# First weight unit of the gate issued among the levels and the chain of the last WKV call

## The edit

TensorE gets a function that issues a given number of the 24 products of the gate's first unit and remembers where it stopped. In the last call (i == 3) it is called in front of waits: one product before the first wait of each of the levels 2 to 5 and one behind the products of the second half (8 in all), 3 in front of the wait for `U` in each chunk, 3 in front of the wait for the state in the second chunk: 17. The other 7 follow the call. These products go to the first accumulator pair, so in layer 1 one pair is skipped on all engines, and the wait for the copy of the output stands behind the first block.

```diff
-                for j in range(4):
-                    if ACC[st["b"] % 2] is ACC[1] and j < 2:
-                        pe.wait_ge(sem["y_done"], c.next("y_done", 2))
+                gate_products(24)
+                unit_wide(HA_hi, HA_lo, 1)
+                st["b"] += 1
+                pe.wait_ge(sem["y_done"], c.next("y_done", 2))
+                for j in range(3):
                     block_wide(HA_hi, HA_lo)
...
+            def gate_products(n):
+
+                a, b = st["gate"], min(st["gate"] + n, 24)
+                if a == 0:
+                    st["b"] += st["b"] % 2
+                    pe.wait_ge(sem["acc_free0"], c.next("acc_free0"))
+                    pe.wait_ge(sem["lo_ready"], c.next("lo_ready"))
+                s = st["u"] % SPLIT
+                for i in range(a, b):
+                    k, t, m = i // 6, i // 3 % 2, i % 3
+                    last = mm(ACC[0][:, t, :], (HA_hi, HA_hi, HA_lo)[m][:, k, P * t:P * t + P],
+                              (w_hi, w_lo, w_hi)[m][:, s, 512 * k:512 * k + 512], start=k == 0 and m == 0, stop=False)
+                if b == 24:
+                    last.then_inc(sem["unit_done"], 1)
+                    st["u"] += 1
+                st["gate"] = b % 24
...
                 for j in range(1, 6):
                     for h in range(2):
+                        if i == 3 and j > 1 and h == 0:
+                            gate_products(1)
                         pe.wait_ge(sem["x_ready"], c.next("x_ready"))
...
                         last.then_inc(sem["t_ready"], 1)
+                    if i == 3 and j > 1:
+                        gate_products(1)
                     if j == 5:
...
                         if i < 2:
                             mod_units(l, 11 + 4 * i, 12 + 4 * i)
+                        if i == 3:
+                            gate_products(3)
                         pe.wait_ge(sem["s_done"], c.next("s_done"))
...
                         turned_keys(i + 1, ch)
+                    if i == 3:
+                        gate_products(3)
                     pe.wait_ge(sem["u_copied"], c.next("u_copied"))
...
# ScalarE, and the same line on VectorE
                     wkv(l, i)
+                e.b += e.b % 2
                 phase()
```

More of the change, by code:

```diff
@@ L476, in phase @@
                 pe.wait_ge(sem["phase_done"], c.next("phase_done", 4))
-            st = {"u": 0, "b": 0, "tp": 0, "at": 0}
+            st = {"u": 0, "b": 0, "tp": 0, "at": 0, "gate": 0}
             def mm(*a, **k):
```

## The computation

```python
h = rms_norm(x, mix_norm[layer])
p = h @ w_in                                  # 256 tokens x 1024, all parts
gate_a, gate_b, u_a, v_a = p[..., :D], p[..., D:2*D], p[..., 2*D:3*D], p[..., 3*D:4*D]
p_b = token_shift_mix(p[..., 4*D:], mu)
y_a = chunked_sgu(u_a, v_a, ...)
y_b = rwkv7_time_mix(p_b, ...)                # for 16 heads, over 256 steps:
#   sa = state @ kk_t
#   state = state * w_t - sa (kk_t a_t)^T + v_t k_t^T ;  y_t = state @ r_t
merged = sigmoid(gate_a) * (y_a @ w_proj_a) + sigmoid(gate_b) * (y_b @ w_proj_b)
x = x + merged @ w_out
```

## Baseline

| | us |
|---|---|
| median of 3 runs | 2738.23 |
| lowest, highest run | 2731.75, 2748.94 |
| profiled execution | 2736.55 |
| its span | 2734.6 |
| TensorE busy | 2612.3 (96%) |
| VectorE busy | 1688.6 (62%) |
| ScalarE busy | 1389.5 (51%) |
| last WKV call, from its first chunk to the gate's first product, layer 0 | 452.29 to 465.55 |
| the same, layer 1 | 1248.46 to 1259.90 |

### One profiled run, no edit

How to read it: one execution, slowest core, us unless ns; L and a number is a source line. 1 busy time by engine, 2 the same in 40 slices (tenths; PEclk the granted TensorE clock), 3 DMA queues, 4 the chain that set the end, 5 groups by cost and what they waited for, 6 DMA issues and landing times.

```text
span 2734.6 us, 45464 instructions
## 1 busy us (share of the span) xinstructions
PE 2612.3 (96%) x18123; PEld 2096.1 (77%) x18123; DVE 1688.6 (62%) x1913; ACT 1389.5 (51%) x1633; POOL 80.5 (3%) x113
## 2 busy tenths in 40 slices
PE   7999988999999999889999999989999999998998
PEld 6887567887888887567878887757888887866886
DVE  5546646765545546657665555687776777555675
ACT  4434433645435444334545445475774774465673
POOL 0002000000000001001000000000000000011000
PEclk9999998999999999999999999998999999999999
DMA  5447743444454449553545544402545455432443
GB/s 213 184 177 246 260 151 119 187 167 185 184 200 174 186 165 329 181 171 131 192 173 191 199 172 161 169 1 107 190 180 200 156 184 180 185 123 106 154 184 123
DMA packets 77707, 474.79 MB, mean 174 GB/s; under 512 B 9358, under 2 KB 13564, under 8 KB 27248
## 3 DMA queue, kind: packets, MB, share of 16 engines
q1 hardware_dynamic: 64656, 437.42, 43.4%
q0 software_dynamic: 8288, 30.93, 3.4%
q10 hardware_dynamic: 4608, 4.20, 0.6%
HBM read 463.81 MB, written 2.13 MB: 170 GB/s over the span
## 4 chain that ended last, share of the span: by engine, by line
PE 81%; DVE 6%; DMA 5%; ACT 4%; issue 1%; DVEq 1%; POOL 0%; ACTq 0%; SPq 0%; POOLq 0%
PE ACC L481 72%; PE TP L557 3%; DMA raw<-wstream 3%; PE MM L481 3%; PE TP L481 2%; DVE w_lo L1640 2%; ACT w_hi L1120 1%; DMA BIAS<-toe 1%; DMA ADW<-wada 1%; ACT XX L1276 1%; DVE ST L2202 0%; DMA PREV<-V 0%; DVE ST L2176 0%; ACT U L1290 0%; POOL BIAS L2536 0%
## 5 line engine op out<-in xcount | busy, mean ns | idle before, releaser
L1640 DVE TENSOR_TENSOR w_lo<-raw,w_hi 128x2048 fp32r<-128x2048 f32 (+2 forms) x371 | 835.9, 2273 | 381.1 <-ACT w_hi L1120 366.9
L1120 ACT ACTIVATE w_hi<-raw 128x2048 fp32r<-128x2048 f32 (+2 forms) x371 | 698.9, 1903 | 383.9 <-DMA raw<-wstream 302.9
L481 PE MATMUL ACC<-w_hi,HA_hi 128*128 128x512 f32 (+1 forms) x2032 | 801.7, 395 | 12.2 <-DVE w_lo L1640 6.0
L481 PE MATMUL ACC<-w_hi,HA_lo 128*128 128x512 f32 (+1 forms) x2032 | 792.3, 390 | 0.0
L481 PE MATMUL ACC<-w_lo,HA_hi 128*128 128x512 f32 (+1 forms) x2032 | 791.6, 390 | 0.0
L481 PEld LDWEIGHTS ACC<-w_hi,HA_hi 128*128 128x128 f32 x2032 | 384.7, 189 | 93.4 <-issue 12.1
L481 PEld LDWEIGHTS ACC<-w_hi,HA_lo 128*128 128x128 f32 x2032 | 384.0, 189 | 80.4
L481 PEld LDWEIGHTS ACC<-w_lo,HA_hi 128*128 128x128 f32 x2032 | 384.7, 189 | 75.8
L481 PE MATMUL ACC<-w_hi,FT_hi 128*128 128x512 f32 x616 | 246.1, 399 | 0.0
L481 PE MATMUL ACC<-w_hi,FT_lo 128*128 128x512 f32 x616 | 244.2, 396 | 0.0
L481 PE MATMUL ACC<-w_lo,FT_hi 128*128 128x512 f32 x616 | 244.1, 396 | 0.0
(11 more groups left out here) (340 smaller groups left out, 2841.6 us busy)
## 6 DMA issues: line engine op xcount, KB each, us to landing
raw<-wstream SPq DMA_DIRECT2D x367, 1024.0 KB, 4.8
ADW<-wada SPq DMA_DIRECT2D x56, 512.0 KB, 3.8
ADW<-wada SPq DMA_DIRECT2D x20, 1024.0 KB, 13.2
BC<-vecs POOLq DMA_DIRECT2D x14, 512.0 KB, 5.9
BIAS<-toe ACTq DMA_DIRECT2D x32, 128.0 KB, 2.8
BC<-mod_scr POOLq DMA_DIRECT2D x6, 512.0 KB, 5.1
MU<-mus POOLq DMA_DIRECT2D x2, 1280.0 KB, 11.0
WA<-lora POOLq DMA_DIRECT2D x2, 1024.0 KB, 10.3
```

Of the source, the lines that this page charges most:

```text
L481: return pe.matmul(*a, skip_group_check=True, **k)
L1120: act.activation(w_hi[:, s, 0:w], unit[:, 0:w], ACT.Copy).then_inc(sem["hi_ready"], 1)
L1640: dve.tensor_tensor(w_lo[:, s, 0:w], unit[:, 0:w], w_hi[:, s, 0:w].bitcast(F32), ALU.subtract).then_inc(sem["lo_ready"], 1)
```

## Forecast, written ahead of the run

TensorE was taken to bound the kernel where the change acts. Hidden products less delays, plus a clock gain, gave 1 to 6 us per layer, likeliest 3.5, so 7 us in all: 2731 us, range 2723 to 2740.

## Timing with the edit

Change in run time: -0.42%.

| | before | after |
|---|---|---|
| median of 17 runs each, us | 2733.01 | 2723.02 |
| lowest, highest, us | 2725.06, 2748.94 | 2717.03, 2739.25 |
| profiled execution (its span), us | 2736.55 (2734.6) | 2722.87 (2721.0) |
| TensorE busy, us | 2612.3 | 2608.7 |
| granted clock over the profiled span | 0.983 | 0.987 |

The ratio is 0.9958, 95% interval 0.9944 to 0.9971: 11.5 us faster (7.9 to 15.3), where 7 us were forecast. The first three runs of the kernel before, from which the forecast of 2731 us was counted down, had a median 5 us above that of all 17.

The account below looks back on a forecast made before the run.

Parts of the forecast that it names:

- The bound: Behind the last WKV call: TensorE work for more than 100 us in both layers, no wait for a weight unit.
- 17 products leave the end of the stage: Gate's first unit: 17 of 24 products move in front of waits, taking 3.9 to 5.3 us per layer off the end.
- Layer 1 also loses the 0.52 us wait for the copy of R: Layer 1, gate's first unit: the 0.52 us wait goes, as the unit moves to the other accumulator pair.
- The price in the waits: Last call's levels and chain: moved products add 1.3 us of delay per layer at full clock, about 3 at half.
- the clock's term: Chain of the last call: with the clock kept up, its own products run at full speed, up to 2 us more.
- likeliest value of 3.5 us a layer: Gain per layer, from a range of 1 to 6 us; 7 us in all, 0.3%.
- The slower side: Last call: clock stays low, products stretch the chain, some 3 us lost per layer, 2744 us; over 1% slower: chance 0.02.

## Afterwards

### Why the prediction was half right

The kernel became 11.5 us faster (7.9 to 15.3), 10.8 us by the mean times. The cause has two parts of about equal size: 17 of the gate's products now run in waits of TensorE inside the last WKV call, and TensorE's clock loses less time at the end of that call.

**Hidden products: about 5.2 us.** Where the clock stays up, the stage from the last call's turned keys to the first transposes of R took 83.48 us in layer 1 with the kernel before, and 80.96 us after. For layer 0 no trace of the kernel before is without a fall; with all 24 products behind the call and no fall it took 83.40 us, and after the change 80.73 us. That is 2.5 us in layer 1 and 2.7 us in layer 0. Comparing all executions at equal clock gives 5.5 us for the kernel (standard error 1.1). In layer 1 two other things lie in the 2.5 us and about cancel: a wait of 1.03 us for the copy of R is gone, and the levels took some 1.5 us longer in the trace after the change than in two others with the same products.

**A clock that loses less time: about 5 us.** With empty waits TensorE's granted clock fell in the chain of the last call in four of eight cases, to 0.50, which is the 1.2 GHz level, and stayed there into the gate's first products. Such a fall made the stage 88.1 to 89.7 us long instead of 83.4 us in layer 0, and 87.1 instead of 83.0 us (the mean of three) in layer 1: 5.3 and 4.1 us. It came in three of four traces in layer 0 and in one of four in layer 1, so 4.0 and 1.0 us on average. With products in the last call the clock fell in two of eight cases, for 3.4 us each time, where the four falls with empty waits lasted 10 to 17 us. The executions say the same by another way: the mean clock rose from 0.9849 to 0.9875, and 0.001 of clock is worth 2.0 us, so 5.2 us (standard error 1.4). That the fill does it, and not the earlier end of the unit, shows in the kernel that computed the 17 products in the waits and all 24 behind them: its clock was 0.9877, while its time stayed at that of the kernel before (ratio 0.9995, 0.9974 to 1.0016). At equal clock it was 4.5 us slower than the kernel before (standard error 1.3), of which the traces show some 2 us, as delay of the levels and the chain; the rest is unexplained. The other parts of the change, the second accumulator pair and the later wait for the copy of R, brought nothing measurable alone (ratio 0.9998, 0.9975 to 1.0021); the chain of layer 1 is 1.1 us shorter with them at the same clock (9.43 and 9.35 against 10.52 us).

The Trainium skill, "TensorE: Matmul & The Clock Gate", section "Part 1: The HAM clock gate", says that the half-rate clock is the default, that activity releases it, and that the monitor's window runs freely, not from the kernel's start. The runs fit the last point in that the same kernel, executed twice, had 0.74 and 1.00 in the same chain; they don't show the window itself.

Point by point:

- *The bound.* The prediction said that TensorE work runs on for over 100 us behind the last call without a wait for weights, so that nothing takes the gain back. Right: TensorE waits for nothing there after the change either, in layer 0 from 461.28 us up to a wait of 1.62 us that ends at 629.45 us, where the next SwiGLU begins.
- *17 products leave the end of the stage, worth 3.9 to 5.3 us a layer: 6.9 us for all 24 in the trace of before, less 1.6 us for the 7 that are left at full clock, or 3.0 us at half.* Right. The gate's products up to the transposes of R took 5.2 us less in layer 0 (50.62 to 45.38 us) and 5.7 us less in layer 1 (51.05 to 45.39 us), at full clock. Of this 3.8 us are the 17 products, as the kernel with all 24 behind the call needs 49.2 us at the same clock; the other 1.4 and 1.8 us are the clock.
- *Layer 1 also loses the 0.52 us wait for the copy of R.* Right: the wait is gone. With the clock up it had been 1.03 us in the kernel before. The term did not enter the prediction's sum.
- *The price in the waits, 1.3 us a layer at full clock.* About right, though the wait for S that it took as 0.17 us in layer 0 is 0.56 us when the clock stays up. At the same clock the chain grew from 10.51 to 11.08 us in layer 0 and from about 9.4 to 9.76 us in layer 1. The levels grew from 23.7 to 24.3 us in layer 0; in layer 1 they took 25.8 us after the change, but 24.3 us with the same eight products in two other kernels, where 23.7 to 24.4 us were measured without them; what made the one case longer is open. Together 0.7 to 1.2 us, once 2.3 us.
- *The step that failed: the clock's term, "up to 2 us more because the chain's own products run at full speed", and a likeliest value of 3.5 us a layer taken between full and half clock.* Here the mis-sizing lies. Without a fall the chain of layer 0 took 10.51 us instead of 13.97 us, so full clock was worth 3.5 us there, not up to 2. In layer 1 it was 1.6 us (12.15 against 10.52 us, both with the kernel before), within the 2 us. Between the two traces the stages were 7.6 and 6.2 us shorter, above the top of the 1 to 6 us that was given. And the clock did not stay at half after the change in either layer, so averaging with that case made the likeliest value too small.
- *What the prediction didn't see at all:* the trace of before was one draw of several. It had the fall in both layers, and the same kernel had it in one layer in the next trace. Read as it stands, that trace promises 13.8 us from the stages; over the executions it is about 10 us by the traces and 11.5 us by the medians. The prediction's two errors, a clock term too small and a fall taken as certain, worked against each other.
- *The slower side*, 2744 us if the clock stays low and every product stretches the chain, did not come. Even with the 17 products serving nothing the kernel was not measurably slower.

What stays open: whether the levels' or the chain's products do more. With only the nine in the chain the ratio was 0.9961 (0.9942 to 0.9979), with only the eight in the levels 0.9975 (0.9953 to 0.9997), and the clocks of the two (0.9867 and 0.9870) can't be told apart. What makes the clock fall in one execution and not in the next was not tried. Two facts of the traces narrow it. In layer 0 TensorE stands idle for 0.96 to 1.60 us inside the first chunk's products with the state, in all eight traces; no engine ends that time, and none of the moved products fills it. All five falls of layer 0 began within 0.8 us of its end, so ahead of the first products moved into the chain, whether there were any or not; three traces have the gap and no fall. The one fall of layer 1 began 5 us into the chain, without such a gap. So how the fill works in layer 0 is not shown, whether it keeps the clock from falling or only makes the falls shorter. A kernel without that gap would tell.

### What to carry to other kernels

A chain of small dependent products on TensorE cost twice here: by its waits, and by a clock that fell in it in half of the cases and was paid for in the big products behind as well. Independent big products in front of the waits paid in both ways, about 5 us each, and three of them (0.68 us) stood in a wait of 0.70 us at full clock for 0.1 to 0.2 us of delay. Before a clock seen in one trace enters a sum, look at the clock of several executions: regress time on it, and compare kernels at equal clock and by mean clock apart.

### What the runs showed of the hardware

- One and the same kernel had 0.74 and 1.00 as the granted clock of the same chain in layer 1, with the same instructions. From the chain's first product on TensorE was busy for 3.8 of 5.0 us in the one execution, and the clock then went to 0.50; in the other it was busy for 3.8 of the same 5.0 us, and the clock stayed at 1.00. The longest single idle time in these 5 us was 0.7 us.
- A fall lasted 3.4 to 17 us here, and ended either within the chain (0.86 over 12.3 us) or only behind six to twelve of the gate's large products.
- In layer 0 five of eight calls had a fall, each within 0.8 us of the end of an idle time of 1.0 to 1.6 us that no engine ended. The other three had that idle time too, and no fall. In layer 1 one of eight calls had a fall, in a trace without such an idle time.
- Over whole executions 0.001 of mean clock was worth 2.0 us of 2730 us, less than the 2.7 us it would be if the kernel were bound by TensorE's clock everywhere (0.1% of the time).
